# Rotary pairs in neighbouring rows, two transfers per swap, and a sum of squares three row blocks later

## The diff under test

Within each head the columns of the weights, gains and rotary tables are put in another order on the host, so that the two rows of a rotary pair lie next to each other instead of 32 apart. A swap then takes two transfers, even rows to odd and odd to even, of 64 rows each, where it took four of 32 rows. There are 31 swaps: five in the latent attention and 13 in each layer of the second block. In the two FFNs of the second block the sum of squares moves from behind row block 3 of the first tile to behind row block 6 of 0 to 7.

```diff
-    def rotary(half, angle):
+    def rotary(angle):
...
-        sign = np.where(np.arange(P) % (2 * half) < half, -1.0, 1.0)[:, None]
+        sign = np.where(i % 2 == 0, -1.0, 1.0)[:, None]
...
-def halves_apart(w):
+def paired(w, half):
 
     n = w.shape[0]
-    return w.reshape(n, -1, 2, 2, 16).transpose(0, 1, 3, 2, 4).reshape(n, -1)
+    return w.reshape(n, -1, 2, half).transpose(0, 1, 3, 2).reshape(n, -1)
...
-            def swap_halves(to, dst, landed):
-
-                for b in range(4):
-                    other = 32 * (b ^ 1)
-                    sp.dma_start(to[32 * b:32 * b + 32, :], AF[other:other + 32, dst:dst + NX]).then_inc(*C.out(landed, 16))
+            def swap_rows(to, dst, landed):
+
+                for row in range(2):
+                    sp.dma_start(to[row:P:2, :], AF[1 - row:P:2, dst:dst + NX]).then_inc(*C.out(landed, 16))
...
-                    linear(1, segs, hi, lo, "free_v", 4, progress("raw_done", 8), between=lambda k: norm_sum(segs) if k == 3 else None)
+                    linear(1, segs, hi, lo, "free_v", 4, progress("raw_done", 8), between=lambda k: norm_sum(segs) if k == 6 else None)
...
-                dve.wait_ge(*C.next("kpe_in" if key else f"rot_in{r}", 64))
+                dve.wait_ge(*C.next("kpe_in" if key else f"rot_in{r}", 32))
```

More of the change, by code:

```diff
@@ L77, in constants @@
     inv = (np.float32(10000.0) ** (-np.arange(16, dtype=np.float32) / np.float32(16))).astype(np.float32)
-    where = np.where((f // 16 % 2)[:, None] == 0, (tok // 64)[None, :], (tok % 64)[None, :]).astype(np.float32)
-    axial = rotary(32, where * inv[f % 16][:, None])
+    where = np.where((f // 32)[:, None] == 0, (tok // 64)[None, :], (tok % 64)[None, :]).astype(np.float32)
+    axial = rotary(where * inv[f % 32 // 2][:, None])
     inv2 = (np.float32(1.0) / np.float32(10000.0) ** (np.arange(0, 64, 2, dtype=np.float32) / np.float32(64))).astype(np.float32)
-    plain = rotary(32, tok.astype(np.float32)[None, :] * inv2[f % 32][:, None])
+    plain = rotary(tok.astype(np.float32)[None, :] * inv2[f // 2][:, None])
     plain[:, PC_MASK:PC_MASK + P] = np.where(i[None, :] >= i[:, None], 0.0, -1e30)
@@ L127, in two, with second_columns @@
     return np.concatenate([w[:, c0:c0 + 64], w[:, c1:c1 + 64]], axis=1)
-def halves_apart(w):
+def paired(w, half):
     n = w.shape[0]
-    return w.reshape(n, -1, 2, 2, 16).transpose(0, 1, 3, 2, 4).reshape(n, -1)
+    return w.reshape(n, -1, 2, half).transpose(0, 1, 3, 2).reshape(n, -1)
+def second_columns(w, m):
+    return columns(w, m * P) if m == 5 or m > 13 else paired(columns(w, m * P), 32)
 def apart(a, b):
@@ L159, in weight_tiles @@
     t += [(8, P, lambda g, c=m * P: columns(g["mla_w_down"][0], c)) for m in range(5)]
-    t += [(8, P, lambda g: halves_apart(two(g["mla_w_down"][0], 640, 640)))]
-    t += [(3, P, lambda g, c=j * 384 + 128: halves_apart(two(g["mla_w_uq"][0], c, c + 192))) for j in range(4)]
+    t += [(8, P, lambda g: paired(two(g["mla_w_down"][0], 640, 640), 16))]
+    t += [(3, P, lambda g, c=j * 384 + 128: paired(two(g["mla_w_uq"][0], c, c + 192), 16)) for j in range(4)]
     t += [(3, P, lambda g, c=h * 192: columns(g["mla_w_uq"][0], c)) for h in range(8)]
@@ L166, in weight_tiles @@
     for l in range(2):
-        t += [(8, P, lambda g, l=l, c=j * 64: two(g["w_in_2"][l], c, c + 256)) for j in range(4)]
-        t += [(8, P, lambda g, l=l, c=m * P: columns(g["w_in_2"][l], c)) for m in range(4, 18)]
+        t += [(8, P, lambda g, l=l, c=j * 64: paired(two(g["w_in_2"][l], c, c + 256), 32)) for j in range(4)]
+        t += [(8, P, lambda g, l=l, m=m: second_columns(g["w_in_2"][l], m)) for m in range(4, 18)]
         for part in range(2):
@@ L206 @@
     ("kn_nope", 1, lambda g: g["mla_k_norm"][:, 0:128]),
-    ("qn_rope", 1, lambda g: halves_apart(twice(g["mla_q_norm"][:, 128:192]))),
-    ("kn_rope", 1, lambda g: halves_apart(twice(g["mla_k_norm"][:, 128:192]))),
+    ("qn_rope", 1, lambda g: paired(twice(g["mla_q_norm"][:, 128:192]), 16)),
+    ("kn_rope", 1, lambda g: paired(twice(g["mla_k_norm"][:, 128:192]), 16)),
     ("conv_w", 264, lambda g: g["ffn_conv_w"].reshape(-1, P)),
@@ L212 @@
     ("g_ffn", 16, lambda g: g["g_ffn_2"].reshape(-1, P)),
-    ("qn_a", 2, lambda g: twice(g["qn_a_2"])), ("kn_a", 2, lambda g: twice(g["kn_a_2"])),
-    ("qn_b", 2, lambda g: twice(g["qn_b_2"])), ("kn_b", 2, lambda g: twice(g["kn_b_2"])),
+    ("qn_a", 2, lambda g: paired(twice(g["qn_a_2"]), 32)), ("kn_a", 2, lambda g: paired(twice(g["kn_a_2"]), 32)),
+    ("qn_b", 2, lambda g: paired(twice(g["qn_b_2"]), 32)), ("kn_b", 2, lambda g: paired(twice(g["kn_b_2"]), 32)),
     ("lq1", 2, lambda g: padded(g["lq1_2"])), ("lk1", 2, lambda g: padded(g["lk1_2"])),
@@ L542, in swap @@
                     sp.wait_ge(sems["rope_made"], turned)
-                swap_halves(ROTATED[r], dst, f"rot_in{r}")
+                swap_rows(ROTATED[r], dst, f"rot_in{r}")
             def swap_for(t):
@@ L549, in swap_for @@
                     sp.wait_ge(sems["kpe_made"], 1)
-                    swap_halves(KPE_TURNED, KPE0, "kpe_in")
+                    swap_rows(KPE_TURNED, KPE0, "kpe_in")
                 if 0 <= n < 4:
```

## The program it belongs to

```python
def apply_axial_rope(x, cos, sin):            # latent attention, 64 of 192 columns of a head
    xr = x.astype(jnp.float32).reshape(*x.shape[:-1], 2, 2, ROPE_FREQS)
    x1, x2 = xr[..., 0, :], xr[..., 1, :]
    out = jnp.stack([x1 * cos - x2 * sin, x1 * sin + x2 * cos], axis=-2)
    return out.reshape(x.shape).astype(x.dtype)
...
def apply_rope(x, cos, sin):                  # second block, heads of 64 columns
    x1, x2 = jnp.split(x.astype(jnp.float32), 2, axis=-1)
    ...
    return jnp.concatenate([x1 * c - x2 * s, x2 * c + x1 * s], axis=-1).astype(x.dtype)
...
def second_block(...):
    for l in range(DEPTH):
        ...
        qa = apply_rope(rmsnorm_2(qa.reshape(B, S, SWA_Q_HEADS, HEAD_DIM), qn_a[l]), cos_a, sin_a)
        ka = apply_rope(rmsnorm_2(ka.reshape(B, S, SWA_KV_HEADS, HEAD_DIM), kn_a[l]), cos_a, sin_a)
        ...                                   # qb and kb alike
        x = x + jnp.einsum('bsm,md->bsd', y, w_out[l])
        h = rmsnorm_2(x, g_ffn[l])
        gate, val = jnp.split(jnp.einsum('bsd,df->bsf', h, w_up[l]), 2, axis=-1)
        gate = centred_dwconv(gate, conv_w[l], conv_b[l])
        x = x + jnp.einsum('bsf,fd->bsd', jax.nn.silu(gate) * val, w_down[l])
```

## Where the time went without the edit

| | before |
|---|---|
| time, median of 3 runs | 3018.36 us (3014.86 to 3019.88) |
| profiled execution | 3016.54 us, span 3014.8 us |
| TensorE busy, matmul / weight load | 2859.0 us (95%) / 2409.7 us (80%) |
| VectorE busy | 1738.0 us (58%) |
| ScalarE busy | 1188.2 us (39%) |
| mean granted TensorE clock | 0.984 |
| DMA | 266.18 MB, 26.2% of 16 engines for the loads and swaps |
| swaps, 124 transfers of 64 KB | issue 0.59 us median, landing 2.6 us |

### Its profile

One profiled execution on the slowest core, in us unless ns is written; L12 is line 12 of the kernel. 1 busy time (PEld: TensorE's weight loads), 2 busy tenths in 40 slices (PEclk: granted clock), 3 DMA queues, 4 the chain that ended last, 5 costly groups with the idle time before them and its releaser, 6 DMA issues.

```text
span 3014.8 us, 37078 instructions
## 1 busy us (share of the span) xinstructions
PE 2859.0 (95%) x14390; PEld 2409.7 (80%) x14390; DVE 1738.0 (58%) x2575; ACT 1188.2 (39%) x1780; POOL 0.2 (0%) x4
## 2 busy tenths in 40 slices
PE   5999889999999888999999999889999998899999
PEld 4998789999999756777888876568888765578887
DVE  5755747654673444446546568756455588665463
ACT  3225533321332365434424345553233454543231
POOL 0000000000000000000000000000000000000000
PEclk9999999999999989999999999999999999999999
DMA  7531023333331121012322232022223221123223
GB/s 272 197 105 36 1 67 126 126 122 111 124 124 65 41 56 37 1 54 87 104 89 98 98 95 64 25 73 95 102 91 107 94 75 41 39 91 103 93 98 105
DMA packets 75822, 266.18 MB, mean 88 GB/s; under 512 B 9728, under 2 KB 13440, under 8 KB 74752
## 3 DMA queue, kind: packets, MB, share of 16 engines
q1 hardware_dynamic: 75648, 263.82, 26.2%
HBM read 253.55 MB, written 2.10 MB: 85 GB/s over the span
## 4 chain that ended last, share of the span: by engine, by line
PE 82%; DVE 6%; ACT 5%; issue 4%; DMA 3%; SPq 0%; DVEq 0%; ACTq 0%
PE psum L614 71%; ACT temps L1162 3%; DVE arena L1611 2%; DVE row_stats L1611 2%; DMA w_raw<-in_weights 2%; PE psum L912 2%; PE psum L1112 1%; ACT arena L1162 1%; DMA arena<-in_ada_first 1%; PE psum L920 1%; PE psum L1086 1%; PE psum L940 1%; ACT w_hi L1162 1%; DVE square_sum L1611 1%; DVE temps L1611 1%
## 5 line engine op out<-in xcount | busy, mean ns | idle before, releaser
L614 PE MATMUL psum<-arena_r,w_hi 128*128 128x512 f32 (+1 forms) x7640 | 2087.8, 372 | 31.0 <-DVE arena_r L1611 23.1
L614 PEld LDWEIGHTS psum<-arena_r,w_hi 128*128 128x128 f32 x7640 | 1392.5, 189 | 243.1 <-issue 70.5
L614 PE MATMUL psum<-arena_r,w_lo 128*128 128x512 f32 (+1 forms) x3820 | 1263.8, 367 | 0.0
L1611 DVE TENSOR_TENSOR w_lo<-w_raw,w_hi 128x1024 fp32r<-128x1024 f32 (+4 forms) x383 | 456.6, 1192 | 598.2 <-ACT w_hi L1162 597.5
L614 PEld LDWEIGHTS psum<-arena_r,w_lo 128*128 128x128 f32 x3820 | 708.7, 189 | 85.2
L1162 ACT ACTIVATE w_hi<-w_raw 128x1024 fp32r<-128x1024 f32 (+4 forms) x383 | 394.5, 1030 | 690.2 <-DMA w_raw<-in_weights 689.8
L1611 DVE SCALAR_TENSOR_TENSOR temps<-psum,vectors,temps 128x511 f32<-128x511 f32 (+1 forms) x264 | 162.0, 656 | 65.7 <-ACT temps L1162 63.6
L1162 ACT ACTIVATE temps<-temps 128x512 f32<-128x512 f32 (+2 forms) x203 | 133.0, 658 | 137.4 <-DVE temps L1611 135.2
L1162 ACT ACTIVATE arena<-psum 128x768 f32<-128x768 f32 (+1 forms) x132 | 95.0, 726 | 174.5 <-PE psum L1099 65.1
L1162 ACT ACTIVATE arena_r<-temps 128x512 fp32r<-128x512 f32 (+1 forms) x103 | 70.7, 686 | 153.8 <-DVE temps L1611 153.8
L1162 ACT ACTIVATE temps<-psum,vectors 128x768 f32<-128x768 f32 (+1 forms) x88 | 78.0, 886 | 103.2 <-PE psum L614 101.6
(11 more groups left out here) (177 smaller groups left out, 1995.3 us busy)
## 6 DMA issues: line engine op xcount, KB each, us to landing
w_raw<-in_weights SPq DMA_DIRECT2D x259, 512.0 KB, 3.3
w_raw<-in_weights SPq DMA_DIRECT2D x64, 704.0 KB, 4.0
arena<-in_ada SPq DMA_DIRECT2D x56, 512.0 KB, 3.6
modulation_weights<-in_ada SPq DMA_DIRECT2D x24, 512.0 KB, 3.6
arena<-in_ada_first SPq DMA_DIRECT2D x4, 2048.0 KB, 23.8
w_raw<-in_weights SPq DMA_DIRECT2D x32, 256.0 KB, 2.6
modulation_weights<-arena SPq DMA_DIRECT2D x120, 64.0 KB, 2.6
X<-in_xt SPq DMA_DIRECT2D x1, 3072.0 KB, 12.8
```

Source lines behind the costliest of these rows:

```text
L614: last = mm(lin_at(t, segs, slots, upper)[:, s:s + m], w[:, c], x(k, s, m), start=(k == 0 and a == 0), stop=(k == n_k - 1 and a == 2))
L1611: op(*args, **kw).then_inc(*C.out(signal))
```

## A guess before measuring

TensorE, 95% busy, was taken as the bound, so only its waits could pay: 3.7 us from swaps plus 1.4 us from the sum of squares make 5.1 us, 0.17%, giving 3013.0 us, range 3008.0 to 3017.5.

## On the chip

The edit hardly moved the run time (-0.26%).

The changed kernel took 3008.12 us (median of 11 runs, 3005.41 to 3014.03), the kernel before 3015.52 us beside it. The ratio is 0.9974, 95% interval 0.9966 to 0.9983: 7.4 us less (5.1 to 10.3 by the interval), where 5.1 us less was forecast.

The account below looks back on a forecast made before the run.

Parts of the forecast that it names:

- within 0.2%: Whole kernel: the outcome of a time within 0.2% of the kernel before, chance 0.54; faster had 0.42, slower 0.04.
- Swaps: Latent attention: fewer transfers ahead of weight loads on SyncE shorten TensorE's waits for ScalarE's norm chain, 3.7 us in all.
- three swaps in series: Latent attention: one swap before the loads of about 1071 us and two after, each giving back 1.2 us.
- slower issue of 64 strided rows: Swaps on SyncE: if over twice as long as 32 rows, 1 us more per chain swap, about 3021 us; slower had 0.04.
- the second block's 26 swaps have slack: Second block: each swap follows a load, and the next load waits for a matmul tile anyway, so no gain there.
- forecast of 3.7 us: Latent attention: the gain from three swaps in series, at 1.2 us each, if an issue keeps its 0.6 us.
- Sum of squares, the count of blocks: Two FFNs: two 0.69 us blocks run in the wait, row 6 waits 0.7 us; 0.7 us gain each, 1.4 us together.
- The root that comes later: FFNs, after the sum of squares: the root comes 1.4 us later; the third tile's split still just precedes its use.
- Sum of squares, its own cost: FFNs: TensorE idles 2.47 us ahead of the sum, then spends about 3.4 us on it; only wait was counted as gain.
- a shorter stretch at the low clock: Clock falls in the long idle, granted 0.67; a shorter low-clock stretch would bring 3009 us, but was held hardly likely.

## Review

### Why the prediction was right in direction and half right in size

The change was forecast at 5.1 us less, 3013.0 us (3018.36 us less 5.1 us is 3013.3 us), with "within 0.2%" as the likeliest case; it was 7.4 us less, 0.26% (0.17 to 0.34%), and 9.0 us less in a second series. The part of the forecast that counted waits came as foretold; what the clock did was left out of the sum.

**Main cause.** TensorE lost less time in two places, each worth about half. In the latent attention the halved swaps let SyncE issue the weight loads earlier: 3.4 us. In the two FFNs of the second block the later sum of squares made the wait for it shorter, and TensorE's clock fell less often behind it: 3.2 to 3.9 us by these traces. The first tile of an FFN took 13.3 us in each before; in two traces of the changed kernel it took 12.65, 10.95, 10.95 and 10.96 us, which is 0.65 us less where TensorE's clock fell in it and 2.35 us less where it stayed up, a mean of 1.9 us for each of two FFNs. 3.4 + 3.9 = 7.3 us, against 7.4 us measured. That is as close as it is by luck: the means over every trace with the sum at its old place (13.1 us) and at its new one (11.5 us) give 1.6 us for each FFN, and 6.6 us in all.

**Swaps: right.** The claim was that a swap of four transfers keeps the next weight load back, that ScalarE stands on that load, that TensorE idles for ScalarE, and that three swaps in series would give back 1.2 us each. With the swaps halved alone the kernel took 3013.13 us against 3016.10 us, and the stretch of the latent attention was 3.4 us shorter in every kernel that halved them there. With eight transfers in place of four, of the same bytes, the kernel took 3028.38 us beside the same kernel before. Counted from one point ahead of them, the loads behind the swaps went 1.5, 1.3, 2.3 and 3.6 us earlier in the changed kernel. Five swaps lie in this stretch, and three count, as the forecast had it: SyncE issues the second and the third when their rows are ready, which came hardly sooner than before, so what a swap ahead of them saves is spent waiting. Doubled, all five counted, and the chain cost 11.6 us. The feared slower issue of 64 strided rows did not come: 0.55 us each, against 0.60 us for 32 rows. That the second block's 26 swaps have slack held too, as far as the runs show: with those left at four transfers the latent attention gained the same 3.4 us and the time was 3014.04 us, against 3013.13 us with all halved. The forecast of 3.7 us (three times 1.2 us is 3.6 us) was 0.2 to 0.3 us high; a swap that waits for a rotation was issued 0.4 us after that rotation had ended, where it had been 0.1 us before the change.

**Sum of squares, the count of blocks: right.** Two blocks of 0.69 us run in the old wait and the block of row 6 then waits 0.7 us past the old start of the sum: a gain of 0.7 us per FFN. At the same clock that is what was measured: 13.3 to 12.65 us with the clock down, 11.67 to 10.95 us with it up. The root that comes later held nothing up: the three tiles behind take 16.3 to 16.4 us in every trace.

**Sum of squares, its own cost: wrong, and this is the step that failed.** The prediction took the 3.4 us that the sum spent as its fixed cost, so that moving it could save only wait; a shorter stretch at the low clock, worth 4 us, was named beside the sum, but with the latent attention's long idle in view. 3.4 us was the cost at half clock: four matmuls 0.85 us apart, with a granted clock of 0.50 in the row, after an idle wait of 2.5 us. At 2.4 GHz they are 0.43 us apart, 1.7 us for four. The Trainium skill, in "TensorE: Matmul & The Clock Gate", section "Wait — 56ns, not 53.3ns?", has matmuls of 512 columns starting 426.7 ns apart at the low clock and 215.7 ns at the high one. The trace agrees on the factor of two, and the sum's fp32 matmuls take twice those times at either level.

So the question was how often the clock falls. In the FFNs of all eight traces:

| sum behind row block | wait inside the first tile | clock fell | first tile, clock down / up |
|---|---|---|---|
| 3 | 2.5 us | 7 of 8 | 13.3 / 11.7 us |
| 6 | 1.8 us | 2 of 6 | 12.65 / 10.95 us |
| 5 | 1.1 us | 0 of 2 | none / 10.3 us |

A fall costs 1.6 to 1.7 us, so a fall in 7 of 8 turned into one in 2 of 6 is worth 0.9 us per FFN on top of the blocks (1.65 x 0.54), by few samples. With the sum alone moved to row block 6 the time was 3.1 us less, and with it at row block 5, where the wait is shortest, 7.9 us less (5.1 to 11.2 us). Whether the clock falls behind such a wait is not fixed: the same wait of 1.8 us kept the clock in one FFN of a trace and lost it in the other. For the start of a kernel the Trainium skill's "TensorE: Matmul & The Clock Gate", section "What's actually happening", says something alike: how many matmuls run at the low clock there is "run-variable".

**What stays open.** The two parts alone add up to 6.1 us by medians, the whole gave 7.4 and 9.0 us; the intervals of single kernels are 5 to 7 us wide and cover this. How often the clock falls is known from 16 FFNs only, so that the shorter wait is what makes a fall rarer is likely, but not shown; what a fall costs is shown. Elsewhere in the program stretches at the low clock also come and go from trace to trace, for no reason that these runs show: between the two FFNs the traces take from 625.0 to 628.8 us. The halved swaps with the sum behind row block 5 were not run together; with the sum there alone the kernel was already as fast, within the intervals, as the changed kernel.

### What to carry to other kernels

When one queue issues both prefetches and swaps that wait for results, count the transfers ahead of each prefetch: here 20 transfers more ahead of loads that were awaited cost 11.6 us, close to 0.6 us of issue each, and 52 fewer where no load was awaited brought nothing that showed. What fewer transfers give back is less where the queue then waits for a result: five halved swaps gave 3.4 us. When TensorE waits a few microseconds, price the work behind the wait at both clock levels and read the granted clock of that stretch before calling its duration a cost. A wait that is shortened by work that is ready can be worth more than the time taken off it: here 1.4 us off the wait was worth 3.0 us where the clock then stayed up. Which position is best depends on what is ready when: the sum behind row block 5 left a first tile of 10.3 us, behind row block 6 one of 10.95 us at the same clock.

### What the runs showed of the hardware

A transfer from SBUF to SBUF took SyncE 0.62, 0.60 and 0.55 us to issue for 16, 32 and 64 rows of 2 KB (4.93/8, 2.41/4, 1.10/2): the number of rows hardly mattered, nor that they lay two apart. In the latent attention it landed 2.0 us after its issue at 32, 64 and 128 KB alike; over all swaps, most of them in the second block, the median was 2.6 us at 64 KB and 3.4 us at 128 KB, without cost here. A matmul of fp32 operands with 512 columns took 0.43 us at 2.4 GHz and 0.85 us at 1.2 GHz, nearly twice the 0.23 us of one of the three split products of a row block (0.69 us) at 2.4 GHz. And one fall of the clock behind a wait of 1.8 or 2.5 us cost 1.6 to 1.7 us, over twice the 0.7 us that the two blocks moved into the wait brought on balance.
